# Grouped-query scores: three products of 64 rows replaced by one of 128 and one of 64

### What does this kernel compute?

```python
D_MODEL, SEQ, DEPTH, HEAD_DIM, A_Q_HEADS, A_KV_HEADS, Q_BLOCK = 1024, 512, 2, 64, 8, 2, 128

def gqa_attention(q, k, v):
    B, S, Hq, hd = q.shape
    Hkv = k.shape[2]
    rep = Hq // Hkv
    q = q.reshape(B, S, Hkv, rep, hd)
    scale = hd ** -0.5

    def block(i):
        qi = lax.dynamic_slice_in_dim(q, i * Q_BLOCK, Q_BLOCK, axis=1)
        s = jnp.einsum('bqgrd,bkgd->bgrqk', qi, k, preferred_element_type=jnp.float32) * scale
        p = jax.nn.softmax(s, axis=-1).astype(v.dtype)
        return jnp.einsum('bgrqk,bkgd->bqgrd', p, v)

    o = lax.map(block, jnp.arange(S // Q_BLOCK))
    return jnp.moveaxis(o, 0, 1).reshape(B, S, Hq * hd)

# in second_block, for each of its 2 layers:
        h = rms(x, g_mix[l]) * (1.0 + sc1) + sh1
        parts = jnp.split(h @ w_in[l], IN_SPLITS, axis=-1)
        ...
        qa = axial_rope_2(rms(qa, q_norm_a[l]), row_cs, col_cs)
        ka = axial_rope_2(rms(ka, k_norm_a[l]), row_cs, col_cs)
        y_a = gqa_attention(qa, ka, va) @ w_branch_a[l]
```

### Which lines change?

The high and low parts of one key head's queries now share the 128 partitions of one tile (one tile for each key head, with the halves the other way round in the second), and the high part of that head's keys stands on both halves. One product of 128 rows gives high by high and low by high together; the third, high query by low key, stays a product of 64 rows, and the low keys move into another buffer. VectorE writes the new layout after the rotation: for a query block two casts and two subtractions of 64 partitions each, where it had one cast and one subtraction of 128; for the key block four casts and two subtractions. The calls of `bank_rope` for the other attention stay as they were.

```diff
--- before.py
+++ after.py
@@ -133,7 +133,7 @@
         def six(v):
             return v.rearrange("p a b -> p (a b)").rearrange("p (a b) -> p a b", b=S)
 
-        u6_hi, u6_lo, U632 = six(u_hi[:]), six(u_lo[:]), six(U32)
+        u6_hi, u6_lo, U632, U6L32 = six(u_hi[:]), six(u_lo[:]), six(U32), six(u_lo[:].bitcast(F32))
 
         def area(off, *shape, parts=P):
             n = 1
@@ -307,8 +307,9 @@
         b_cos = area(2 * P, S)
         b_sin = area(2 * P + S, S)
         B0 = 2 * P + 2 * S
-        g_qh, g_ql = u6_hi[:, 0:4, :], u6_lo[:, 0:4, :]
-        g_kh, g_kl = u6_hi[:, 4, :], u6_lo[:, 4, :]
+        g_q = (u6_hi[:, 0:4, :], u6_lo[:, 0:4, :])
+        g_k = (u6_hi[:, 4, :], u6_lo[:, 4, :])
+        g_kl = h_lo[:, 0:2, S:T_ALL]
         g_nm, g_sel = u6_hi[:, 5, :], u6_lo[:, 5, 0:P]
         g_va = [area(B0 + i * S, NT, P) for i in range(2)]
         GR0 = B0 + 2 * S
@@ -358,10 +359,13 @@
             out = []
             for kv in range(2):
                 r, m = slice(64 * kv, 64 * kv + 64), slice(64 * kv, 64 * kv + 8)
-                out.append(([(g_qh[r, j, :], g_kh[r, :]), (g_ql[r, j, :], g_kh[r, :]), (g_qh[r, j, :], g_kl[r, :])],
-                            (g_nm[m, :], g_sel[m, 64 * kv + 2 * j + kv:64 * kv + 2 * j + kv + 1]
+                q = g_q[kv]
+                out.append(([(q[:, j, :], g_k[kv]), (q[r, j, :], g_kl[r])], (g_nm[m, :], g_sel[m, 64 * kv + 2 * j + kv:64 * kv + 2 * j + kv + 1]
                              .to_broadcast([8, P]))))
             return out
+
+        def g_key_block(k, n, c):
+            return k[:, c * P:(c + 1) * P] if n == 0 else k[:, c // 2, (c % 2) * P:(c % 2 + 1) * P]
 
         def dil_part(t6, th, g, a):
 
@@ -1096,7 +1100,7 @@
                     for n in range(len(halves[0][0])):
                         for kv in range(2):
                             q, k = halves[kv][0][n]
-                            pe.matmul(bank(2 * (s % 2) + kv), k[:, c * P:(c + 1) * P], q, start=(n == 0), stop=False)
+                            pe.matmul(bank(2 * (s % 2) + kv), g_key_block(k, n, c), q, start=(n == 0), stop=False)
                     if s == 0:
                         pe.wait_ge(maxt_sb, t.next(maxt_sb))
                     for kv in range(2):
@@ -2635,13 +2639,29 @@
                 finish(dve.tensor_tensor(tm, tm, qc, ALU.add))
                 heard()
                 finish(dve.tensor_tensor(tm, tm, root, ALU.mult))
+                if hi is None:
+                    return
                 finish(dve.tensor_copy(hi, source))
                 finish(dve.tensor_tensor(lo, source, back, ALU.subtract), rope_done)
 
             def gqa(layer):
                 def rope(i):
-                    hi, lo = (g_kh, g_kl) if i == 0 else (g_qh[:, i - 1, :], g_ql[:, i - 1, :])
-                    bank_rope(g_tm, g_qc[i % 2], g_r[i % 2], hi, lo, g_tm, hi.bitcast(F32))
+                    bank_rope(g_tm, g_qc[i % 2], g_r[i % 2], None, None, None, None)
+                    A, B = slice(0, 64), slice(64, 128)
+                    if i == 0:
+                        dve.tensor_copy(g_k[0][A], g_tm[A, :])
+                        dve.tensor_copy(g_k[1][B], g_tm[B, :])
+                        dve.tensor_copy(g_k[0][B], g_tm[A, :])
+                        finish(dve.tensor_copy(g_k[1][A], g_tm[B, :]))
+                        tm = halves(g_tm)
+                        dve.tensor_tensor(g_kl[A], tm[A], halves(U632[A, 4, :]), ALU.subtract)
+                        finish(dve.tensor_tensor(g_kl[B], tm[B], halves(U6L32[B, 4, :]), ALU.subtract), rope_done)
+                        return
+                    qa, qb = (v[:, i - 1, :] for v in g_q)
+                    dve.tensor_copy(qa[A], g_tm[A, :])
+                    finish(dve.tensor_copy(qb[B], g_tm[B, :]))
+                    dve.tensor_tensor(qa[B], g_tm[A, :], U632[A, i - 1, :], ALU.subtract)
+                    finish(dve.tensor_tensor(qb[A], g_tm[B, :], U6L32[B, i - 1, :], ALU.subtract), rope_done)
 
                 def maxima(j, part=range(NT)):
                     for i in part:
```

### What does the profiler show before the change?

How to read it: one execution, slowest core, us unless ns; L and a number is a source line. 1 busy time by engine, 2 the same in 40 slices (tenths; PEclk the granted TensorE clock), 3 DMA queues, 4 the chain that set the end, 5 groups by cost and what they waited for, 6 DMA issues and landing times.

```text
span 3598.0 us, 45143 instructions
## 1 busy us (share of the span) xinstructions
PE 3462.9 (96%) x17184; PEld 2724.0 (76%) x17184; DVE 2141.8 (60%) x2850; ACT 1230.7 (34%) x1526; POOL 332.7 (9%) x334
## 2 busy tenths in 40 slices
PE   7999999999999998999998999999999999999999
PEld 3677768888888676678886477878888577878887
DVE  6457558666666465576667566366667665355443
ACT  1235435112213355342225333342223433333222
POOL 0000102001002000010003010011001010001000
PEclk9999999999999998999999999999999999999999
DMA  8221202322232122034442011234443011222222
GB/s 337 82 78 53 75 0 83 128 106 93 97 125 90 57 77 74 21 141 164 163 163 78 31 66 54 88 124 169 163 163 135 32 66 47 82 106 94 93 94 105
DMA packets 52252, 359.58 MB, mean 100 GB/s; under 512 B 5960, under 2 KB 6600, under 8 KB 11024
## 3 DMA queue, kind: packets, MB, share of 16 engines
q1 hardware_dynamic: 35744, 256.92, 20.2%
q10 hardware_dynamic: 16368, 100.73, 7.6%
HBM read 355.31 MB, written 2.32 MB: 99 GB/s over the span
## 4 chain that ended last, share of the span: by engine, by line
PE 52%; issue 32%; DVE 11%; ACT 4%; DMA 1%; POOL 1%; DVEq 0%; ACTq 0%; POOLq 0%
PE pair L548 21%; PE pair L1045 11%; PE pair L616 3%; DVE arena L2190 2%; PE pair L1115 2%; PE pair L586 2%; PE pair L719 1%; PE pair L878 1%; DVE w_lo L2105 1%; PE pair L560 1%; PE pair L967 1%; ACT w_hi L1399 1%; PE pair L1187 1%; PE pair L942 1%; DVE arena L2465 1%
## 5 line engine op out<-in xcount | busy, mean ns | idle before, releaser
L2105 DVE TENSOR_TENSOR w_lo<-raw,w_hi 128x2048 fp32r<-128x2048 f32 x221 | 506.9, 2294 | 263.8 <-ACT w_hi L1399 258.1
L1399 ACT ACTIVATE w_hi<-raw 128x2048 fp32r<-128x2048 f32 x221 | 421.6, 1908 | 661.1 <-PE pair L548 608.5
L548 PE MATMUL pair<-h_hi,w_hi 128*128 128x512 f32 (+2 forms) x1856 | 597.4, 364 | 5.7 <-DVEq L2087 2.7
L548 PE MATMUL pair<-h_hi,w_lo 128*128 128x512 f32 (+2 forms) x1856 | 594.5, 362 | 0.0
L548 PE MATMUL pair<-h_lo,w_hi 128*128 128x512 f32 (+2 forms) x1856 | 594.3, 362 | 0.0
L548 PE MATMUL pair<-u_hi,w_hi 128*128 128x512 f32 (+3 forms) x1152 | 388.4, 373 | 10.2 <-DVE x L2146 5.8
L2190 DVE SCALAR_TENSOR_TENSOR arena<-arena,cact 128x256 f32<-128x256 f32 x756 | 375.7, 520 | 19.5
L548 PE MATMUL pair<-u_hi,w_lo 128*128 128x512 f32 (+3 forms) x1152 | 381.9, 368 | 0.0
L548 PE MATMUL pair<-u_lo,w_hi 128*128 128x512 f32 (+3 forms) x1152 | 381.2, 367 | 0.0
L548 PEld LDWEIGHTS pair<-h_hi,w_hi 128*128 128x128 f32 (+2 forms) x1856 | 309.1, 183 | 67.4 <-issue 7.3
L548 PEld LDWEIGHTS pair<-h_hi,w_lo 128*128 128x128 f32 (+2 forms) x1856 | 308.9, 183 | 62.3
(11 more groups left out here) (359 smaller groups left out, 4961.7 us busy)
## 6 DMA issues: line engine op xcount, KB each, us to landing
raw<-in_wt_dram SPq DMA_DIRECT2D x222, 1024.0 KB, 4.8
arena<-in_modw_dram ACTq DMA_DIRECT2D x78, 1024.0 KB, 4.9
arena<-in_modw_dram SPq DMA_DIRECT2D x18, 1024.0 KB, 7.2
arena<-negm_rows_dram ACTq DMA_DIRECT2D x16, 384.0 KB, 4.3
arena<-in_fconst_dram ACTq DMA_DIRECT2D x2, 2688.0 KB, 9.8
x<-in_xt_dram SPq DMA_DIRECT2D x1, 3072.0 KB, 16.4
arena<-in_brope_dram ACTq DMA_DIRECT2D x4, 640.0 KB, 3.9
out_dram<-x SPq DMA_DIRECT2D x1, 2048.0 KB, 7.2
```

The lines of the kernel that those rows point to most:

```text
L548: mm = pe.matmul(pp[p][0:m, lo:hi], a[0:rows, k * width + c0:k * width + c0 + m], b[0:rows, k, lo:hi], start=(k == 0 and i == 0), stop=(k ...
L1399: act.activation(w_hi[slot][:], raw[slot][:], ACT.Copy).then_inc(w_hi_done, 1)
L2105: dve.tensor_tensor(w_lo[slot][:], raw[slot][:], w_hi[slot][:].bitcast(F32), ALU.subtract)\
```

### How long did it take before?

| | before |
|---|---|
| time, median of 3 runs | 3612.27 us (3611.25 to 3614.24) |
| the profiled execution's own time | 3599.83 us |
| its span in the trace | 3598.0 us |
| TensorE matmul busy | 3462.9 us, 96% |
| VectorE busy | 2141.8 us, 60% |
| ScalarE busy | 1230.7 us, 34% |
| chain that ended last | TensorE 52%, issue 32%, VectorE 11%, ScalarE 4% |

### What happened to the run time?

The edit hardly moved the run time (+0.37%).

| | before | after |
|---|---|---|
| time, median | 3612.49 us (3611.25 to 3614.24, 6 runs) | 3626.88 us (3617.73 to 3634.27, 6 runs) |
| ratio to before | | 1.0037, 95% interval 1.0022 to 1.0051 |
| span of the profiled execution | 3598.0 us | 3632.5 us |
| TensorE matmul busy | 3462.9 us | 3489.5 us |
| VectorE busy | 2141.8 us | 2155.9 us |

The kernel is slower by 14.4 us. The two spans are 34.5 us apart, but that is not the price of the change: VectorE's first rotation of the first changed layer starts at 1965.31 us in the one trace and at 1984.84 us in the other, so 19.5 us have gone before the change's first instruction. What the change costs is read inside the attention.

The account below looks back on a forecast made before the run. Pace set in turns by TensorE (score loop) and VectorE (query rotation, maxima). 3.8 us a layer, 7.6 in both, perhaps 1 for the key block, written as 3612.3 + 8.2 = 3620.5 us; range 3614.5 to 3627.0.

Parts of the forecast that it names:

- TensorE gains nothing: Score products on TensorE: three pairs of 64 rows become two full products and one pair, about 0.7 us either way.
- A query block costs VectorE 1.14 us more: After the rotation: further casts 0.44 and subtractions 0.70 us; blocks 3, 4 pay all, block 2 about 0.3; 2.6 a layer.
- Changes between 64 and 128 rows cost about 0.1 us each: Maxima steps on TensorE: each gains two row changes; six such steps on the chain per layer, about 1.2 us.
- The two together cost 3.8 us a layer: Attention of both layers: VectorE's 2.6 us and the row changes' 1.2 us a layer, 7.6 us in both layers.
- The key block may cost 1 us: Key block's four more VectorE instructions: slack under a 5.5 us projection, perhaps 1 us more where it delays the first maxima.
- The strongest way to the other side: VectorE's additions hide behind queued projections and maxima, row changes cost nothing, about 3614 us; within 0.2% was given 0.43.

### Why was the prediction right, and what it lacked?

The kernel was forecast at 3620.5 us, and slower by over 0.2% was held likeliest; it took 3626.88 us, 0.37% more than before. The direction and most of the reasons held. A loss of some 6 us, through TensorE's clock, was not foreseen, and without it the sum would have been close. That the time still lies in the stated range, 0.1 us below its top of 3627.0, is in part luck: three of the six runs lie above it.

The main cause is VectorE's added work after the rotation: two casts and two subtractions of 64 partitions for a query block instead of one of each of 128. With this work alone, and the products as before, the kernel took 1.0035 of the time before; the whole change took 1.0037; the new products alone took 1.0004 (0.9992 to 1.0016), no difference clear of the noise. The loss reaches the time in two ways: directly, by delaying the row maxima (3.4 us a layer with this work alone), and through TensorE's clock, which falls to half, 1.2 instead of 2.4 GHz, in the first score steps behind the longer stage of the maxima (3.1 us a layer). In the traces the two changed layers together are 16.3 us longer: 8.3 in the stages of the maxima, 6.3 by the clock, 1.3 by the key block in one layer, and 0.4 in what is left.

- *TensorE gains nothing, because the products of 64 rows already ran side by side.* Right. A score step takes 3.24 us before and 3.23 after. The forecast had read starts instead of counts: six products of 64 rows were three pairs, each starting 0.23 us behind the last, and a product of 128 rows took 0.24 us.
- *A query block costs VectorE 1.14 us more; blocks 3 and 4 pay all of it and block 2 some 0.3 us beyond its slack, 2.6 us a layer.* Right for blocks 3 and 4, small for block 2. The piece from first cast to first maximum grew from 1.30 to 2.43 us, 1.13. With VectorE's work alone, at the full clock, the stage from the first maxima product to the transposes of the maxima grew by 3.4 us, from 33.64 to 37.01: blocks 3 and 4 took 1.11 and 1.05 us more, block 2 1.28. What the sum lacked there is an addition of block 2 that took 1.77 us instead of 0.69: the delay put it beside GpSimd's product for the next block. That the one slows the other is read from their overlap; no run takes them apart.
- *Changes between 64 and 128 rows cost about 0.1 us each, six steps with two changes, 1.2 us a layer.* The price was half of what it is: the starts show 0.1 us on either side of a change, and a maxima step grew from 0.69 to 1.09 us, by 0.40 for two changes. Little of it reaches the time: the products alone lengthened the stage by 1.7 us, and on top of VectorE's work, with which they overlap, by 0.8 us (37.81 against 37.01). With all four products of 128 rows, and so no change of rows in a step, a step that waits for nothing took 0.91 us, yet the stage 37.67 us at the full clock, 0.14 less than in the change: the stage does not follow the step. The Trainium skill, TensorEngine Tiling (Array Packing), section Key Properties, says that changing the tiling mode drains TensorE; the starts in the trace, 0.33 us apart at a change instead of 0.23, agree.
- *The two together cost 3.8 us a layer.* 4.15 us was measured in both layers, 33.65 to 37.79 and 33.64 to 37.81 us. That this is so close is partly luck: VectorE's term was too small (2.6 for 3.4) and that of the row changes too large (1.2 for 0.8).
- *The key block may cost 1 us.* In the first layer nothing: from its rotation to the first maxima product 12.77 us before, 12.73 after. In the second 1.34 us: 11.38 to 12.72. The forecast's sum adds 8.2 us where its terms, 7.6 and 1, make 8.6; nothing hangs on that.
- *What the sum lacked: the clock.* The forecast added up durations at the full clock. After the change the first four score steps of each layer ran at a mean granted clock of 0.76 of the full one, and the score loop (first score product to last output product) took 61.08 and 61.04 us instead of 57.54. Before it fell, TensorE had gone through a longer stage of the maxima, in which it stood 5.0 us (37.79 less 32.82 us busy) where it had stood 3.7 (33.65 less 29.95), the longest waits 1.68 and 1.40 us for a maximum and 1.32 us ahead of the transposes. With five unread products in front of each of the last two the clock stayed full in the one trace taken, and the loop took 57.92 us in both layers, 6.3 us less in all. The kernel then took 1.0023 of the time before (1.0013 to 1.0033); on 3612.49 us that is 3620.8 us. What was left without the half clock is about what had been forecast.

What was shown of the clock, and what was not: VectorE's delay with the old products brings the half clock in both layers, and more products for TensorE ahead of the loop take it away, so it hangs on what TensorE does in the stage of the maxima, and the 128-row products in the loop are not needed for it. The lower clock stood at the head of the loop in 7 layers of the 8 in which the change, or its VectorE part or its products alone, ran as they were; in none of 4 with the kernel before; and in none of 4 with more work for TensorE in the stage (waits filled, or all products of 128 rows), though in one of these, with all products of 128 rows, it had fallen earlier, inside the stage. The timed runs agree with these few traces. Their mean granted clock was 0.9863 of the full one for the kernel before on the same chip (30 runs), 0.9844 with VectorE's work alone (7), 0.9853 with the new products alone (12), 0.9867 with the waits filled (12) and 0.9864 with all products of 128 rows (10). One stretch as after the change, 14.5 us at 0.76, lowers the mean of 3630 us by an estimated 0.001: two such stretches fit the run with VectorE's work, one fits the products alone, none the other two.

Which side of TensorE's work decides stays open. It is not the time that TensorE stands alone: with the new products alone it stood 2.2 us in the stage (35.31 less 33.07 us), less than the 3.7 before, and one layer of two lost the clock all the same; with all products of 128 rows it stood 5.4 us (37.67 less 32.23) and the loop kept it. The Trainium skill, TensorE: Matmul & The Clock Gate, section "A second HAM failure mode: psum-queue depth-cycling", tells of a kernel whose clock swings because TensorE idles briefly and often between groups of matmuls. The trace after the change has such waits ahead of the fall, five of 0.23 to 1.68 us in the first layer; but the kernel before has six of 0.16 to 1.32 us there and keeps the full clock, so the waits alone do not tell the two apart.

The strongest way to the other side, that VectorE's work would hide behind projections and the time stay at 3614 us, is refuted by the run with that work alone (1.0035, interval 1.0022 to 1.0048).

### What carries over to other kernels?

Before fewer and fuller matmuls are made of products that use half the rows, read the distance between their starts: where two already start together, as here, a full product saves nothing, and the layout that it needs has to be paid for. An instruction on half the partitions cost here what one on all cost (casts 0.42 and 0.43 us, subtractions 0.69 and 0.69), so a split of one write into two doubled it. And where a delay lands on an engine that feeds TensorE, price the clock as well as the wait: here, in the change's first trace, the stretch behind the delay lost another 3.1 us a layer to the lower clock, beside the 4.15 us of the delay itself.

### What did the runs show of the hardware that was not expected?

TensorE's granted clock fell to half behind a stage with no single wait over 1.73 us in the first trace of the changed kernel, and in one layer with the new products alone behind a stage with none over 1.33 us; before the change, with the stage at 33.6 us in place of 37.8 and waits of up to 1.33 us, it did so in none of four layers. In the second execution of the changed kernel it fell inside the maxima stage too (mean clock 0.92 and 0.88), at a cost of 2.8 and 4.5 us. Ten added 128-row products a layer cost no time in the stage (37.87 and 37.85 us against 37.79 and 37.81) and gave back 3.1 us a layer in the loop behind it.

A VectorE addition of two 128x512 operands took 0.69 us, and 1.44 and 1.76 us in the two layers of the changed kernel where GpSimd multiplied at the same time.
